# Down weights of an expert as one 4 MB transfer in a mixture-of-experts layer

**Profiler page.** One profiled execution on the slowest core, in us unless ns is written; L12 is line 12 of the kernel. 1 busy time (PEld: TensorE's weight loads), 2 busy tenths in 40 slices (PEclk: granted clock), 3 DMA queues, 4 the chain that ended last, 5 costly groups with the idle time before them and its releaser, 6 DMA issues.

```text
span 1301.3 us, 21597 instructions
## 1 busy us (share of the span) xinstructions
PE 1077.5 (83%) x8158; PEld 631.2 (49%) x8159; DVE 488.9 (38%) x850; ACT 284.9 (22%) x350; POOL 26.2 (2%) x56
## 2 busy tenths in 40 slices
PE   9999999999998677767778888767766788866774
PEld 8999888868876333323323333322322333322321
DVE  5543399996535222232222222232222222232223
ACT  5333265246422111110011111110000011110002
POOL 1202020000000000000000000000000000000000
PEclk9999999999999898787889999887888799997877
DMA  8546533533669599999999999999999999999994
GB/s 324 190 158 187 194 130 129 194 130 145 243 226 388 238 430 428 427 431 431 428 427 429 432 428 428 428 432 429 428 428 429 432 428 428 428 433 428 428 428 195
DMA packets 59355, 448.74 MB, mean 345 GB/s; under 512 B 4094, under 2 KB 4224, under 8 KB 35648
## 3 DMA queue, kind: packets, MB, share of 16 engines
q1 hardware_dynamic: 58320, 446.71, 83.2%
q0 software_dynamic: 720, 0.60, 0.4%
q10 hardware_dynamic: 288, 1.06, 0.2%
HBM read 446.25 MB, written 2.10 MB: 345 GB/s over the span
## 4 chain that ended last, share of the span: by engine, by line
PE 52%; DMA 38%; DVE 4%; issue 3%; ACT 2%; SPq 1%; DVEq 0%; ACTq 0%
DMA wbuf<-in_ffn_w_up 33%; PE bank L1628 16%; PE bank L1307 8%; PE bank L1425 7%; PE bank L1384 5%; PE bank L1661 4%; DMA arena<-in_ffn_w_up 3%; PE bank L1673 2%; PE bank L1609 2%; PE bank L1356 2%; DMA wbuf<-in_ffn_w_down 2%; DVE w_split L848 1%; PE bank L1333 1%; SPq L432 1%; PE bank L1618 1%
## 5 line engine op out<-in xcount | busy, mean ns | idle before, releaser
L1628 PE MATMUL bank<-wbuf,arena 128*32 128x256 f32 (+1 forms) x2656 | 249.7, 510 | 127.7 <-DMA wbuf<-in_ffn_w_up 111.6
L1628 PEld LDWEIGHTS bank<-wbuf,arena 128*32 128x32 f32 (+1 forms) x2656 | 113.9, 142 | 266.8 <-DMA wbuf<-in_ffn_w_up 129.9
L1256 DVE TENSOR_TENSOR y<-bank,y 128x512 f32<-128x512 f32 x240 | 146.2, 680 | 135.4 <-PE bank L1673 135.4
L1208 DVE TENSOR_TENSOR arena<-bank,arena 128x128 f32<-128x128 f32 (+1 forms) x30 | 9.4, 313 | 496.5 <-ACT arena L768 496.5
L848 DVE TENSOR_TENSOR w_split<-wbuf,w_split 128x4096 fp32r<-128x4096 f32 x29 | 128.2, 4421 | 79.6 <-ACT w_split L619 79.5
L619 ACT ACTIVATE w_split<-wbuf 128x4096 fp32r<-128x4096 f32 x29 | 105.2, 3627 | 149.1 <-DMA wbuf<-in_w_in 121.4
L763 ACT ACTIVATE arena<-bank 128x256 f32<-128x256 f32 (+1 forms) x30 | 12.6, 419 | 553.4 <-PE bank L1628 553.4
L1661 PE MATMUL bank<-wbuf,arena 128*32 128x512 f32 (+1 forms) x960 | 126.7, 595 | 0.9 <-DMA wbuf<-in_ffn_w_down 0.9
L1628 PE MATMUL bank<-hT,arena 128*32 128x256 f32 (+1 forms) x432 | 87.3, 518 | 37.1 <-DMA arena<-in_ffn_w_up 26.9
L1673 PE MATMUL bank<-arena 32*128 32x512 f32 (+1 forms) x480 | 93.4, 615 | 26.6 <-ACT arena L773 26.6
L1628 PE MATMUL bank<-arena 128*32 128x256 f32 (+1 forms) x432 | 87.2, 517 | 0.0
(11 more groups left out here) (329 smaller groups left out, 987.9 us busy)
## 6 DMA issues: line engine op xcount, KB each, us to landing
wbuf<-in_ffn_w_down SPq DMA_DIRECT2D x60, 2048.0 KB, 21.7
wbuf<-in_ffn_w_gate SPq DMA_DIRECT2D x45, 2048.0 KB, 18.7
wbuf<-in_ffn_w_up SPq DMA_DIRECT2D x45, 2048.0 KB, 23.1
wbuf<-in_w_in SPq DMA_DIRECT2D x21, 2048.0 KB, 7.7
hT<-in_ffn_w_gate SPq DMA_DIRECT2D x15, 2048.0 KB, 26.8
arena<-in_ffn_w_up SPq DMA_DIRECT2D x15, 2048.0 KB, 31.2
wbuf<-in_w_out SPq DMA_DIRECT2D x8, 2048.0 KB, 8.1
y<-in_x SPq DMA_DIRECT2D x4, 1024.0 KB, 8.6
```

The costliest lines, as they stand in the source:

```text
L1256: V.tensor_tensor(cols, bank[SCATTER_BANK[s]][:, :], cols, ALU.add).then_inc(y_added, 1)
L1628: ins = mm(bank[4][S * j:S * (j + 1), 0:width], xTe[:, kk * S:(kk + 1) * S], weights[j // (J // 2)][:, a:a + width], start=(kk == 0), stop ...
```

**Timings so far.**

| | before |
|---|---|
| median of 3 runs | 1302.52 us |
| profiled execution | 1303.06 us, span 1301.3 us |
| mean granted clock of TensorE | 0.915 of full speed |
| TensorE matmul busy | 1077.5 us (83%) |
| VectorE busy | 488.9 us (38%) |
| ScalarE busy | 284.9 us (22%) |
| moved by DMA | 448.74 MB, mean 345 GB/s over the span |
| chain that ended last | PE 52%, DMA 38%, of it `wbuf<-in_ffn_w_up` 33% |
| `wbuf<-in_ffn_w_down` | 60 issues of 2048 KB, median 21.7 us from issue to landing |

**Task.**

```python
def hier_moe(x, wg, bg, we, be, w_gate, w_up, w_down):
    B, S, D = x.shape
    t = x.reshape(B * S, D)
    g_logits = (t @ wg + bg).astype(jnp.float32)
    g_prob = jax.nn.softmax(g_logits, axis=-1)
    g_top_v, g_top_i = lax.top_k(g_prob, 1)
    grp = g_top_i[:, 0]
    e_logits = (jnp.einsum('td,gde->tge', t, we) + be).astype(jnp.float32)
    e_sel = jnp.take_along_axis(e_logits, grp[:, None, None], axis=1)[:, 0]
    top_v, top_i = lax.top_k(e_sel, TOP_K_INNER)
    ...
    for gi in range(N_GROUPS):
        h = jax.nn.silu(jnp.einsum('td,edf->tef', t, w_gate[gi])) * jnp.einsum('td,edf->tef', t, w_up[gi])
        y = y + jnp.einsum('tef,efd->td', h * combine[:, gi, :, None], w_down[gi])
```

**Change tried.** The view of the down weights in memory now has both halves of an expert, and one transfer of 4 MB fills both halves of `wbuf[:, 2]`, with one semaphore. The down product waits for that semaphore ahead of q = 0 and for nothing ahead of q = 2. The expert's number is read from the table once more into a register ahead of the wait for `down_done`.

```diff
-    down_v = ffn_w_down[0].rearrange("g e (h p b) d -> (g e h) p b d", h=2, b=2)
+    down_v = ffn_w_down[0].rearrange("g e (h p b) d -> (g e) p h b d", h=2, b=2)
...
             def load_down(e):
-                load(2, 0, down_v[e * 2])
-                load(2, 1, down_v[e * 2 + 1])
+                dst = wbuf[:, 2, :, :].rearrange("p h (b d) -> p h b d", b=2)
+                sp.dma_start(dst, down_v[e]).then_inc(w_full[2][0], 16)
...
                 load_second_half(e)
+                of_down = sp.value_load(tables[0:1, bass.ds(j + L_EXPERT, 1)], min_val=1, max_val=NE - 1)
                 sp.wait_ge(down_done, blocks)
-                load_down(e)
+                load_down(of_down)
...
                 for q in range(QF):
-                    if q % 2 == 0:
-                        pe.wait_ge(w_full[2][q // 2], load * 16 + 16 * (W_LOADS[2][q // 2] + 1))
+                    if q == 0:
+                        pe.wait_ge(w_full[2][0], load * 16 + 16 * (W_LOADS[2][0] + 1))
```

**Effect.** The kernel needs nearly the same time, 0.17% more.

The changed kernel takes 1305.23 us (median of 22 runs, 1301.61 to 1307.45); the kernel before took 1302.76 us in the runs beside it (22 runs, 1299.72 to 1304.35). The ratio is 1.0017, 95% interval 1.0011 to 1.0023, so the change costs about 2.5 us by the medians. The profiled execution of after took 1307.45 us, span 1305.7 us; it is the slowest of the 22, so a difference between the two profiles can be larger than that between the medians.

What follows compares the result with a forecast made beforehand. The prediction took the stream of expert weights to bound the kernel where the change acts; 1302.5 us minus about 1.5 us for fewer seams, with about 0 lost at the end, gave 1301.0 us, range 1298 to 1304.5.

Steps and rivals of the forecast that it cites:

- the expert loop is bound by its stream of weights: In the expert loop, DMA engines stay busy at 428 to 430 GB/s; each expert's 12.58 MB takes 29.3 us.
- 13 us of queued requests cover a late TensorE: In the loop, some 13 us of earlier requests lie queued, so a down-weight wait of a few us doesn't pause the stream.
- one seam (the change from one transfer to the next) less for each expert: In the weight stream, a guessed gain of 0.03 to 0.1 us per expert, times 30 experts, 1 to 3 us.
- awaiting the whole costs about 0 at the end: At the last down product: weights landed by 1280, product starts at 1281.16, so the wait costs at most 0.5 us.
- a 4 MB transfer might stream less well or spread unevenly: Down weights, 293 us in all: 2% worse streaming gives 1308 us; chance of slower by over 0.2% was 0.11.

**Why the prediction was wrong.**

The forecast was 1301.0 us, 1298 to 1304.5: a small gain from fewer transfers, and next to nothing lost by the later start. Measured were 1305.23 us, 2.5 us more than before.

The cause, outright: in the last expert there is no further transfer whose pace hides a wait. The down weights are the last 4 MB of the stream and land 9.7 us after the last up weights. Before, TensorE could start the down product (the matmuls with the down weights) on the first 2 MB; now, where it arrives early, it stands idle until all has landed, up to 2.7 us, its clock falls to half during the wait or just behind it, and the product takes up to 6.4 us in place of 3.6. With 4 MB transfers kept in all experts but the last, which got its two transfers and two semaphores back, the kernel took 1302.51 us, ratio to before 1.0004 (0.9995 to 1.0013); with the transfers of before and the wait alone moved it took 1303.66 us, ratio 1.0015 (1.0005 to 1.0026), beside 1.0017 (1.0011 to 1.0023) of the whole change. With matmuls on a constant added ahead of the last wait for up weights, so that TensorE came early to the last down product, the kernel that awaits the whole took 4.6 us more than the one that doesn't (1307.05 against 1302.41).

- That the expert loop is bound by its stream of weights, 29.3 us for each expert, was right. 26 experts took 762.87 us before and 762.77 after, though TensorE's waits for down weights went from 0.9 to 28 us.
- That 13 us of queued requests cover a late TensorE was nearly right. In the profile after, the rate dipped once, near 478 us, to 303 GB/s, and the stream took 0.8 us longer in all; the dip is in all five profiles in which the loop awaits the whole and in none of the other three, but in the kernel with only the last expert split the stream took no longer.
- That one seam (the change from one transfer to the next) less for each expert is worth 1 to 3 us failed. The two traces differ by 0.1 us over 26 experts. The section "Anatomy of one DMA — SWDGE (gpsimd) path" of the Trainium skill's page "DMA: Bandwidth & Descriptors" states that the semaphore write's own bubble on trn2 is about one cycle. By that, the trace agrees, for transfers that the sync engine issues, since 26 completions fewer bought nothing that shows. It was a gain guessed without a row, and it set the sign of the forecast.
- That awaiting the whole costs about 0 at the end, at most 0.5 us, is the step that failed for the outcome: it costs 2.6 us between the two profiles, and most of the 2.5 us between the medians. Three readings went into it. First, the landing was taken from the stretch in which the DMA engines go idle, 1280 us. The second half's landing in the trace before, issue at about 1255.5 plus 25.5 us, is 1281.0, about 1 us later than the bytes; the same page of the Trainium skill, in its section on why a DMA increments its semaphore by 16 and not by 1, says that the engines finish independently and only the full 16 means that all has landed. The trace agrees in so far as the rate falls to 98 and 49 GB/s in the last 2 us of the stream after, some engines still at work, and the wait ends only at 1282.70. Second, the start of the down product, 1281.16, was read from one execution in which the gate and up product ahead of it took 6.5 us at the low clock. Where that runs at full clock, 3.7 us, TensorE arrives nearly 3 us earlier, before the weights. A margin of near zero in one execution was taken for a fixed one. Third, no term stood for the clock after an idle wait, 1.5 to 2.7 us on this one product.
- That a 4 MB transfer might stream less well or spread unevenly, the named way to slower (1308 us), didn't happen: 429 GB/s in both, the single transfer of the last expert landed 9.72 us after the last up weights where the second of two landed after 9.71 and 9.73, and 29 such transfers cost nothing measurable in the kernel with only the last expert split.

The time missed the upper end of the range by 0.7 us. How the 2.5 us divide between the late start and the clock differs from execution to execution and wasn't measured run by run. The time from the first issue of the stream to the landing of the last up weights was 835.1, 835.0 and 834.9 us in the three kernels with the first half awaited alone in all or all but the last expert, and 835.4 to 835.9 us in the four with whole waits throughout, which speaks for an early part of 0.3 to 0.9 us; but it was 835.1 us in the kernel with only the last expert split, which awaits the whole everywhere else and has the dip too. How much of the cost is such an early part stays open.

**What to carry to other kernels.**

In this kernel, whose expert loop is bound by its weight stream, a coarser wait was free in the loop or nearly so and paid at the end of the stream: look at the last transfer by itself, and keep it in pieces, with the first product starting on the first piece. A margin between landing and use that is read from one execution must be read against what the use's start depends on, here the clock of the product ahead. Merging transfers that already ran back to back on a full queue gained nothing here.

**What the runs showed of the hardware.**

- Being early can be worth less than nothing for TensorE: in one execution it came 3 us early to a wait, lost the clock (1.00 to 0.50 while idle for 2.7 us) and finished the last product 16.12 us after the last up weights' release; in another, with the same waits, it came late, at the low clock in the product before, and finished after 13.46 us.
- Idle waits of 1.6, 2.7 and 2.7 us ahead of the last down product went with 5.1, 6.4 and 5.4 us for it; a wait of 0.84 us in its middle left the clock at 1.00. The fall came after 1.2 to 1.3 us of idleness in the first two, and in the third only after 2.9 us, when the product had just begun.
- The granted clock in an equal place differs between executions: the last gate and up product took 3.66, 5.02, 5.20, 6.32, 6.33 and 6.52 us in the six profiles in which nothing was added ahead of it. These are six kernels, but in the two with 3.66 and 6.33 us TensorE runs the same matmuls and waits up to this point, apart from a branch that isn't taken. How much of the spread of one kernel's times (4.6 us over 22 runs of the kernel before) this explains wasn't measured.
- The last bytes and the landing are not one: in the kernel before the DMA engines were idle from 1280 and the last transfer landed at 1281.0.
- The 12 small matmuls on a constant, recorded as 24, took 2.73 us, more than was assumed for them, and where they began just as the weights landed they cost this full time.
